# A hybrid transformer step: the second gates' exponential one step later, step 9's sums ahead of the first turn, and the last 32 tokens normed in quarters

## What was changed

In the first query pass, ScalarE's exponential for the second group of gates stands at step 11 and no longer at step 10, and TensorE runs its steps up to and with step 9 ahead of the first turn. At the end, 96 rows of tile 1 are normed at step 552 and stored by a transfer of their own. The last 32 rows are copied there into a tile of quarters (token and quarter on 128 partitions, 256 columns); after the last sums VectorE adds the PSUM bank to it in one instruction, ScalarE squares it with a sum for each partition, TensorE adds the four quarters' sums and spreads them, GpSimd takes the power -0.5, and VectorE multiplies by it and by the gain, which TensorE had spread in quarters before. One transfer stores them.

```diff
--- before.py
+++ after.py
@@ -50,7 +50,7 @@
 FFN_AT = (0, 2, 3, 5)
 HN_AT = {(l, t): NORM_AT[k] + NORMS[k][1].index(t) + 1 for l in range(2) for k in FFN_NORM[2 * l:2 * l + 2]
          for t in NORMS[k][1]}
-PEER_AT = {4: {2: 1, 0: 5}, 6: {1: 9}, 8: {2: 10, 0: 14}, 9: {1: 18}}
+PEER_AT = {4: {2: 1, 0: 5}, 6: {1: 9}, 8: {2: 10, 0: 14}, 9: {1: 17}}
 
 COL = {0: 0, 2: 128, 1: 160}
 ROWS = {0: 128, 1: 128, 2: 32}
@@ -89,7 +89,7 @@
          17: (2, 0, 2), 18: (2, 2, 4), 19: (2, 4, 6), 20: (2, 6, 8), 21: (2, 8, 10), 22: (2, 10, 12), 23: (2, 12, 14),
          25: (2, 14, 16), 27: (3, 0, 2), 28: (3, 2, 4), 29: (3, 4, 6), 30: (3, 6, 8), 31: (3, 8, 10), 32: (3, 10, 12),
          33: (3, 12, 14), 35: (3, 14, 16)}
-GATES = {10: 1, 22: 2, 32: 3}
+GATES = {11: 1, 22: 2, 32: 3}
 
 
 def step_plan():
@@ -360,6 +360,11 @@
 
 
         SQ = Hf[:, D:2 * D]
+
+
+
+        LQ, LSQ = (Arena(ARf, z + 256 * k, ARENA)(256) for k in range(2))
+        lss = Arena(ARf, z + 512, ARENA)(4)
         SQT = QT.rearrange("p a b -> p (a b)")[:, 0:256].rearrange("p (a b) -> p a b", b=32)
 
 
@@ -523,8 +528,12 @@
             for i, t in enumerate((2, 0, 1)):
                 R = slice(0, ROWS[t])
                 eng.wait_ge(S("Hn"), NORM_AT[8] + i + 1)
+                if t == 1:
+                    R = slice(0, 96)
                 d(T["o_y"][R, t, :], Hn[R, t, :]).then_inc(out, 16)
-            eng.wait_ge(out, 16 * 10)
+            eng.wait_ge(S("Hn"), NORM_AT[10] + 1)
+            d(T["o_y"][96:128, 1, :].rearrange("r (q f) -> q r f", q=4), LSQ).then_inc(out, 16)
+            eng.wait_ge(out, 16 * 11)
 
         @block.gpsimd
         def _(eng):
@@ -646,6 +655,9 @@
                 g.indirect_dma_start(UV[:, sl, :], None, T[f"uv{layer}"], bass.IndirectOffsetOnAxis(
                     ap=idx[:, c:c + 1], axis=0)).then_inc(S(f"uv_in{sl}"), 16)
 
+            eng.wait_ge(S("x_peer"), NUNIT + 1)
+            g.tensor_tensor(lss[:, 2:3], lss[:, 1:2], mhalf[:, 0:1], ALU.pow).then_inc(S("o_rs0"), 1)
+
         @block.scalar
         def _(eng):
             s = nc.scalar
@@ -670,7 +682,7 @@
                         eng.wait_ge(S("x_mix"), FFN_AT[FFN_NORM.index(k)] + i + 1)
                     else:
                         eng.wait_ge(S("x_peer"), PEER_AT[k][t])
-                    R = slice(0, ROWS[t])
+                    R = slice(0, ROWS[t] if k < 9 else 96)
                     ch.link(s.activation(Hn[R, t, :], X[R, t, :], ACT.Square, accum_out=ssn[R, t:t + 1]))
                     s.activation(rtn[R, t:t + 1], ssn[R, t:t + 1], ACT.Sqrt, bias=EPS, scale=1.0 / D)\
                         .then_inc(S("rms"), 1)
@@ -1090,8 +1102,14 @@
             mixer1(3)
             run.upto(32 * 14 + 8)
             norm(8)
+            run.upto(32 * 17 + 8)
+            norm(9)
+            for q in range(4):
+                r = s.activation(LQ[32 * q:32 * q + 32, :], X[96:128, 1, 256 * q:256 * q + 256], ACT.Copy)
+            r.then_inc(S("rms"), 1)
             run.upto(NSTEP)
-            norm(9)
+            eng.wait_ge(S("x_peer"), NUNIT)
+            s.activation(LSQ, LQ, ACT.Square, accum_out=lss[:, 0:1]).then_inc(S("rms"), 1)
 
         @block.vector
         def _(eng):
@@ -1656,9 +1674,17 @@
             mixer1(3)
             run.upto(32 * 14 + 8)
             norm(8, last=True)
+            run.upto(32 * 17 + 8)
+            norm(9, last=True)
             run.upto(NSTEP)
-            peer_add(NUNIT - 1)
-            norm(9, last=True)
+            eng.wait_ge(S("rms"), NORM_AT[10] + 1)
+            eng.wait_ge(S("vsum"), NSTEP)
+            v.tensor_tensor(LQ, LQ, PS[:, 7, 0:256], ALU.add).then_inc(S("x_peer"), 1)
+            eng.wait_ge(S("spread"), len(SPREAD) + 1)
+            v.tensor_scalar(lss[:, 1:2], PS[:, 3, 0:1], 1.0 / D, EPS, ALU.mult, ALU.add).then_inc(S("x_peer"), 1)
+            eng.wait_ge(S("o_rs0"), 3)
+            v.scalar_tensor_tensor(out=LSQ, in0=LQ, scalar=lss[:, 2:3], in1=PS[:, 2, 0:256], op0=ALU.mult,
+                                   op1=ALU.mult).then_inc(S("Hn"), 1)
 
         @block.tensor
         def _(eng):
@@ -2109,6 +2135,8 @@
                     if j >= 1:
                         score(j - 1)
                     if j == (9 if mp else 8):
+                        if mp == 0:
+                            run.upto(10)
                         turn(0)
                 score(15)
                 turn(1)
@@ -2264,7 +2292,14 @@
             mixer1(3)
             eng.wait_ge(S("sc"), 16)
             spread(8)
+            for q in range(4):
+                mm(PS[32 * q:32 * q + 32, 2, 0:256], ones[0:1, 0:32], gB[0:1, 256 * q:256 * q + 256], start=True,
+                   stop=True, skip_group_check=True)
             run.upto(NSTEP)
+            eng.wait_ge(S("rms"), NORM_AT[10] + 2)
+            for q in range(4):
+                r = mm(PS[32 * q:32 * q + 32, 3, 0:1], RP[:, :], lss[:, 0:1], start=True, stop=True)
+            r.then_inc(S("spread"), 1)
 
 
 def layout(inputs):
```

## The program it belongs to

```python
def rmsnorm(x, g):
    y = x32 * lax.rsqrt(jnp.mean(x32 * x32, axis=-1, keepdims=True) + EPS)
    return y * g

def peer(h, w_query, sub_keys, u_emb, v_emb):      # 8 heads, 128 x 128 experts, top 16
    qry = (xb @ w_query).reshape(PEER_BLOCK, PEER_HEADS, 2, PEER_DQ // 2)
    sc = jnp.einsum('thpd,pnd->thpn', qry, sub_keys)
    s1, i1 = lax.top_k(sc[:, :, 0], PEER_TOPK)
    s2, i2 = lax.top_k(sc[:, :, 1], PEER_TOPK)
    ...
    top_s, sel = lax.top_k(cand_s, PEER_TOPK)
    idx = jnp.take_along_axis(cand_i, sel, axis=-1)
    gate = jax.nn.softmax(top_s, axis=-1)
    act = jax.nn.gelu(jnp.einsum('thed,td->the', u_emb[idx], xb))
    return jnp.einsum('the,thed->td', gate * act, v_emb[idx])

def trunk(x, ...):
    for l in range(DEPTH):
        x = x + mixer(rmsnorm(x, p['norm_mix'][l]))
        x = x + peer(rmsnorm(x, p['norm_ffn'][l]), ...)
    y = rmsnorm(x, p['norm_final'])
```

## Baseline

| What | Value |
|---|---|
| median time, 3 runs | 1852.84 us |
| the profiled execution's own time | 1855.93 us |
| its span | 1854.2 us |
| busy: PE, DVE, ACT, POOL | 65%, 66%, 40%, 38% |
| chain that ended last, by engine | DMA 49%, PE 24%, DVE 16%, ACT 6%, issue 4%, POOL 1% |
| gathers (576 x 1 MB), share of 16 DMA engines | 79.3% of the span |
| moved by DMA, mean | 717.10 MB, 387 GB/s |
| ACT_TABLE_LOAD, each | 1283 ns |
| POOL power on 128x1 (L631) | 0.58 us |
| ACT copy on 128x256 (L911), reading of the sum | 0.38 us, 0.19 us |

### Profiler output for the unedited kernel

The page is one execution under the profiler, slowest core; times in us unless marked ns, Lnnn a source line. Parts: engine busy times, 40 slices in busy tenths (PEclk is TensorE's granted clock), DMA queues, the critical chain, the costliest instruction groups (busy, mean ns, idle before and its releaser), DMA issues.

```text
span 1854.2 us, 24816 instructions
## 1 busy us (share of the span) xinstructions
PE 1196.2 (65%) x9062; PEld 724.2 (39%) x9062; DVE 1230.1 (66%) x3076; ACT 742.1 (40%) x2012; POOL 707.8 (38%) x651
## 2 busy tenths in 40 slices
PE   9999865565666568665777476756656644444443
PEld 9995642343244246532365154533234400000000
DVE  5556578888665574587675765558665667767664
ACT  3434344544333353374343342356343334333322
POOL 2121434444343333242332444435433354544442
PEclk9999975677878669876888578778768755555555
DMA  6765899999999999999899999999999999999996
GB/s 229 242 244 183 308 419 408 392 353 422 418 419 419 420 394 417 416 420 416 352 418 417 412 418 419 418 422 364 420 419 418 403 422 422 422 421 422 421 421 280
DMA packets 115513, 717.10 MB, mean 387 GB/s; under 512 B 13271, under 2 KB 14423, under 8 KB 41150
## 3 DMA queue, kind: packets, MB, share of 16 engines
q0 software_dynamic: 82944, 604.02, 79.3%
q1 hardware_dynamic: 31438, 110.20, 15.6%
q10 hardware_dynamic: 1008, 1.29, 0.2%
HBM read 711.34 MB, written 4.12 MB: 386 GB/s over the span
## 4 chain that ended last, share of the span: by engine, by line
DMA 49%; PE 24%; DVE 16%; ACT 6%; issue 4%; POOL 1%; ACTq 0%; DVEq 0%; POOLq 0%
DMA sb_AR<-in_uv,sb_idx 46%; DVE sb_AR L1220 7%; PE PS L1697 7%; PE PS L2063 5%; DMA sb_W<-in_w 3%; PE PS L1872 2%; PE PS L1775 1%; POOL sb_AR L646 1%; ACT sb_DG L721 1%; PE PS L2077 1%; DVE sb_X L1212 1%; ACT sb_gl L718 1%; PE PS L1683 1%; ACT L718 1%; PE PS L2184 1%
## 5 line engine op out<-in xcount | busy, mean ns | idle before, releaser
L646 POOL DMA_INDIRECT sb_AR<-in_uv,sb_idx x576 | 676.4, 1174 | 1005.1 <-PE PS L2063 916.9
L1220 DVE CUSTOM_DVE_ANT_0 sb_AR<-sb_AR 128x1024 f32<-128x1024 f32 x576 | 704.2, 1223 | 477.1 <-DMA sb_AR<-in_uv,sb_idx 476.1
L2063 PE MATMUL PS<-sb_AR,sb_DG 128*32 128x256 f32 x4608 | 485.9, 520 | 525.5 <-ACT sb_DG L721 506.3
L718 ACT ACTIVATE sb_gl<-sb_dots 128x1 f32<-128x1 f32 x576 | 116.3, 202 | 872.7 <-DVE sb_dots L1220 870.8
L2063 PEld LDWEIGHTS PS<-sb_AR,sb_DG 128*32 128x32 f32 x4608 | 118.0, 128 | 828.9 <-ACT sb_DG L721 724.4
L1697 PE MATMUL PS<-sb_hT,sb_W 128*128 128x128 f32 (+1 forms) x2048 | 315.0, 316 | 5.5 <-DMA sb_W<-in_w 5.4
L1697 PEld LDWEIGHTS PS<-sb_hT,sb_W 128*128 128x128 f32 x2048 | 293.3, 215 | 47.8 <-issue 22.6
L721 ACT ACTIVATE sb_DG<-sb_GR,sb_gl 128x32 f32<-128x32 f32 x576 | 185.1, 321 | 18.7
L718 ACT ACT_TABLE_LOAD x70 | 89.8, 1283 | 1.2
L698 ACT ACTIVATE sb_AR<-sb_Hn 32x1024 f32<-32x1024 f32 x72 | 75.8, 1053 | 3.0 <-PE PS L1962 1.5
L1142 DVE FIND_INDEX8 sb_AR<-sb_AR 128x8 uint32<-128x128 f32 (+1 forms) x216 | 69.4, 329 | 0.0
(11 more groups left out here) (397 smaller groups left out, 1354.2 us busy)
## 6 DMA issues: line engine op xcount, KB each, us to landing
sb_W<-in_w SPq DMA_DIRECT2D x176, 512.0 KB, 8.2
sb_AR<-in_uv,sb_idx POOLq DMA_INDIRECT x576, 16.6
sb_AR<-in_w SPq DMA_DIRECT2D x10, 512.0 KB, 6.4
sb_mixT<-in_kc SPq DMA_DIRECT2D x2, 1024.0 KB, 9.4
sb_hT<-in_vc SPq DMA_DIRECT2D x2, 1024.0 KB, 18.8
sb_AR<-in_w SPq DMA_DIRECT2D x1, 1536.0 KB, 8.9
out_o_k<-sb_AR SPq DMA_DIRECT2D x1, 1152.0 KB, 9.4
sb_X<-in_x SPq DMA_DIRECT2D x2, 512.0 KB, 7.3
```

What stands on the lines that cost most here:

```text
L646: g.indirect_dma_start(UV[:, sl, :], None, T[f"uv{layer}"], bass.IndirectOffsetOnAxis(ap=idx[:, c:c + 1], axis=0)).then_inc(S(f"uv_in{sl}" ...
L718: ch.link(s.activation(gl[:, sl:sl + 1], dots[:, sl:sl + 1], ACT.Gelu_apprx_tanh))
L1220: v.tensor_tensor_reduce(UV[:, sl, 0:D], UV[:, sl, 0:D], Hrep[:, u % 2, :], 1.0, 0.0, ALU.mult, ALU.add, dots[:, k:k + 1]).then_inc(S("dot ...
L2063: r = mm(PS[32 * q:32 * q + 32, 6 + u % 2, 0:256], DG[:, dg, :], UV[:, sl, o:o + 256], start=(c == 0), stop=(c == 31), skip_group_check=True)
```

## Measured

The kernel needs nearly the same time, 0.29% less.

| | median | runs |
|---|---|---|
| kernel before | 1851.24 us (1848.61 to 1858.57) | 12 |
| changed kernel | 1848.07 us (1843.39 to 1851.96) | 12 |

The ratio is 0.9971, with a 95% interval from 0.9959 to 0.9983: about 5.4 us less. The medians of the twelve runs stand 3.2 us apart and their means 4.3 us, and the runs of either kernel spread over 8 to 10 us. So the third decimal of a ratio can't be relied on; what follows goes by ratios with their intervals. The profiled execution of the changed kernel took 1846.21 us (span 1844.5 us), that of the kernel before 1855.93 us (span 1854.2 us). The two differ by 9.7 us, more than the kernels do, so a pair of traces must be read piece by piece here.

What follows compares the result with a forecast made beforehand. It took DMA as nearly full after the first query pass, so most of that gain should reach the end; -2.0 - 3.6 - 0.6 + 0.9 = -5.3 us gives 1847.5 us, range 1844.0 to 1851.0.

Steps and rivals of the forecast that it cites:

- the first query pass: Gathers there move up by about 2.0 us, most of it reaching the end since DMA is nearly full: -2.0 us.
- the chain at the end: From the last sums to the last store's issue, 6.8 us before, estimated at 3.2 us after: -3.6 us.
- the last transfer: At the end, the final store is a quarter as large: -0.6 us of the 3.0 us that remain.
- the early store of 96 rows: In the gathers' stretch, its 384 KB take DMA time at 421 GB/s: +0.9 us.
- the wait: In the first query pass, GpSimd waits 7.18 us before issuing the next gather at 217.92, behind step 9's sums.
- its two causes: First query pass: exponential's table loads delay the scores' copy, and step 9's sums stand behind the turn, which starts 1.2 us earlier.
- the new order of the sums: Step 9 summed right after the scores at 211.5: its gather issued near 212.2, step 10's sums about 2.2 us earlier.
- the old chain: At the end of the kernel before, last sums to the last store's issue: 1851.20 - 1844.41 = 6.8 us.

Runs made afterwards that it cites:

- its first part alone: Kernel before with the second gates' exponential at step 11 and step 9's sums ahead of the first turn, end as before: ratio 0.9985 [0.9975, 0.9995].

## Looking back

### Why the prediction held in its sum, and where it missed

Forecast were 1847.5 us, a ratio of 0.9971, from four terms: 2.0 us less from the first query pass, 3.6 us less from the chain at the end, 0.6 us less from the last transfer, and 0.9 us more for the early store of 96 rows. Measured were 0.9971 [0.9959, 0.9983], and 0.9983 [0.9973, 0.9993] when the same kernel was run again, which gives 0.9977 or 4.3 us as the mean of both.

That the first ratio equals the forecast in every digit is luck. Term by term the runs give 2.8 us less for the first query pass (timed alone) and, from the traces, 3.6 us less for the chain, 0.9 us more for the last transfer and 0.9 us more for the early store: 4.6 us less in all. The first query pass gave 0.8 us more than forecast and the last transfer cost 1.5 us more, and these two errors partly cancel.

**Main cause.** The second gates' exponential, with its two function table loads of 1.28 us each, stood on ScalarE ahead of the copy of the last scores that the first turn needs. TensorE waited 3.18 us for that copy, its granted clock fell from 1.00 to 0.50, and the sums of steps 9 and 10 stood behind the turn; the gathers that need their slots were issued 12.5 and 15.3 us after step 8's dot product, and the DMA engines had a share of 0.19 from 215 to 220 us. With the exponential moved one step later and nothing else changed, the ratio was 0.9976 [0.9962, 0.9991], as much as the whole change; TensorE waited 1.40 us, its clock stayed at 1.00, and the two gathers came after 9.0 and 11.8 us.

**The first query pass: the wait was rightly named and its sum of 2.0 us near what was timed, but the split between its two causes was wrong.** The prediction gave the exponential 1.2 us and the new order of the sums the rest. With the exponential alone the turn stood 1.8 to 2.2 us earlier after step 8's dot product than in the kernel before and took 1.09 us in place of 1.97 us. With step 9's sums alone put ahead of the turn, 0.9995 [0.9981, 1.0008] was measured: the gather behind step 9 came early (7.2 us after step 8's dot product), and the next one then waited 4.70 us, to 12.8 us. The next one is the one that counts: in all ten executions step 24 began 38.4 to 39.4 us after it. TensorE works its instructions off in one order here, so to take one step's sums forward fills a gap, but the following step still waits behind the turn and a query block. Both together took 2.8 us off (0.9985 [0.9975, 0.9995]), against 2.0 us forecast.

**What the prediction left out is the clock.** It priced the turn's earlier start and the new order, and had no term for matmuls that run faster. The turn's 1.97 us in the profile before is its time at the lower of TensorE's two levels (1.2 GHz), after the wait; 1.09 us is its time at 2.4 GHz. From the turn's start to the gather behind step 10's sums the kernels with the old order of the sums took 6.1 to 7.6 us where the clock had fallen (four executions) and 4.7 us at full clock (the exponential alone). So of the 3.3 to 4.6 us by which the exponential alone brought that gather forward, 1.8 to 2.2 us are the turn's earlier start and 1.3 to 2.8 us the clock. With the new order the same stretch took 4.0 us at full clock, so the order itself is worth some 0.8 us. In the three executions with the exponential at the later step in which the turn took 1.09 us, steps 8 to 24 took 49.8 to 50.4 us. In the two others, both with the whole change and one of them with its last store cut in four, the turn took 1.97 us and those steps 52.5 and 54.6 us, where the kernel before has 54.7 us. So the same kernel gained 4.9 us there in one execution and 0.1 us in the other. In both executions with the slow turn step 9's gather had landed late: its dot product began 4.35 and 3.37 us after step 8's, and 2.9 us after it in the three others. Why it landed late no run shows. The Trainium skill ("TensorE: Matmul & The Clock Gate", section "What's actually happening") says that activity releases the throttle, and that the same kernel shows different counts of slow matmuls in different runs; the traces agree, with a turn of 1.09 us in one execution of the changed kernel and of 1.97 us in the other, and with a mean granted clock over the first 20 us of 0.83 and 0.91 in the two executions of the kernel before.

**The chain at the end held.** From the start of step 575's dot product to the last store's issue are 9.81 us before and 6.17 us after: 3.6 us less, as forecast, though the pieces differ. The forecast's 6.8 us for the old chain, said to count from the last sums, are those from the start of the add; the new chain took 2.73 us from there, where 3.2 us were estimated. The four small matmuls took 0.29 us where 0.6 us was estimated, and the first add began 0.42 us later behind the last sums than the old one did (2.21 us of idle time in place of 1.79 us), for which no run gives a reason.

**The last transfer is the term that was mis-sized.** It was put at 0.6 us less, because it is a quarter as large, and it takes 0.87 us more: 3.87 us from issue to end for 128 KB, against 3.0 us for 512 KB. The store's own issue takes 0.66 us in place of 0.33 us, and its data start 1.3 us after that issue begins, in place of 0.8 us. Its access pattern has the four quarters outermost, and in the trace it moves at most 100 GB/s at a busy share of 0.2 to 0.3, where the 512 KB store moved 347 to 473 GB/s at 0.8 or more; so its 128 KB take 1.8 us, and the 512 KB took 1.4 us. Cut into four transfers of 32 rows each, it reached 162 to 171 GB/s at a share of 0.5 or 0.6, started after 0.8 us and ended after 3.49 us. The Trainium skill ("DMA: Bandwidth & Descriptors", section "Rules for kernel authors") states the rule that fits: an outermost dimension of a size below 16 confines the whole transfer to at most that many engines. The trace agrees, with about four engines' share of the 16.

**The early store held.** Steps 551 to 556 take 13.3 us in all five executions with the 96 rows normed there, and 12.4 us in the five without: 0.9 us. DMA's share is 1.01 to 1.03 there, and 384 KB at 421 GB/s come to 0.9 us. The norm's own 5.7 us on ScalarE and 2.3 us on VectorE cost nothing that shows there.

**What stays open.** By the traces the new end is worth 12.8 - 10.0 - 0.9 = 1.9 us. Timed alone, with the first part undone, it gave 1.0004 [0.999, 1.0018] and 1.0007 [0.9996, 1.0017], which leaves no room for it; beside that, the whole change and its first part alone differ as they should (0.9977 on the mean against 0.9985, 1.5 us). Why the new end shows with the first part and not without it wasn't settled. With the sums alone the trace shows 2.9 us less from step 8 to step 24 and the time 0.9995 [0.9981, 1.0008], 0.9 us; one profiled execution isn't the mean of twelve. The stretch from step 24 to step 551, in which the changed kernels differ only by four matmuls that spread the gain, took 1519.8 to 1528.2 us in ten executions, and step 0 began between 177.7 and 185.9 us, so gains of 2 us are hard to see in any one pair of runs.

### What to carry to other kernels

Where an engine serves several streams in one queue, look for what stands ahead of the item that others wait for: a function table change moved from ahead of a copy to behind it took some 4 us off the kernel. Price not only the wait but also the clock behind it: in all four executions in which TensorE waited 2.8 to 3.2 us for the turn its granted clock then fell to 0.50, and in two others it did so with waits of 1.4 and 1.8 us. Before a small transfer is counted as cheap, look at its outermost dimension and at the DMA share while it moves. And where executions of one kernel wander by several microseconds, cut the traces into stretches between fixed events; stretches that agree within 0.2 us over the kernels that share them (the last 19 steps, the end) can be read one by one, a whole span can't.

### What was not expected of the hardware

TensorE's speed differs between executions before any changed instruction, and the start of the steps differs by up to 8 us (177.7 to 185.9 us). It isn't only chance. In all five executions of kernels with step 9's sums ahead of the turn, the four first matmuls on the gain take 3.78 us; in all five without, they take 1.98 us, and the mean granted clock from 8 to 12 us is then 0.57 to 0.66. These lines are of the changed kernel and of the kernel before:

```profile
6.00 3.78 PE L1709 MATMUL PS<-sb_gB,sb_ones 1*128 1x512 f32 x4
9.71 2.88 PE L1748 MATMUL PS<-sb_ones 128*128 128x96 f32 x12
```

```profile
5.98 1.98 PE L1683 MATMUL PS<-sb_gB,sb_ones 1*128 1x512 f32 x4
7.89 1.60 PE L1722 MATMUL PS<-sb_ones 128*128 128x96 f32 x12
```

In the first group the granted clock reads 1.00 in all of the first 20 us, although these matmuls take nearly twice as long as in the second. So that reading doesn't show their speed, and the lengths of the matmuls are the better guide there. In the second group the start of the steps goes with the mean clock from 12 to 20 us: step 0 began at 177.7 and 178.3 us with 1.00, at 180.5 and 180.4 us with 0.74 and 0.76, and at 185.9 us with 0.55.

The instructions are the same there, and the edit stands some 200 us later in TensorE's program. On the mean step 0 begins at the same time in both groups (180.3 and 180.6 us), but it is spread over 1.9 us in the first and over 8.1 us in the second. No run tells the cause.
